# An MLP up-projection by seven products of half depth instead of eight, in blocks of 256 units

## What was changed

It takes 2 strips of 128 units as a block, so there are 16 blocks. The first two are computed as before. In the other 14, the two chunks of 384 tokens go through a scheme of seven products: a pair of strips by two halves of the depth is a 2x2 matrix of weights, two halves of the depth by two chunks a 2x2 matrix of activations. Seven products of half the depth (4 steps of 3 matmuls of 384 columns), of blocks and of sums of blocks, give the four results after additions. The sums of the activations (t1 to t4) are made once, during the two plain blocks; the sums of the weights (S1 to S4) in every block by GpSimd, with their high parts by ScalarE; the results are added by VectorE from PSUM into the SBUF tile mix and squared there. The chunk of 320 tokens (PA, PB) is computed as before, and the down-projection takes 2 pieces of w_down per block, with its tiles in another order.

```diff
-FI = 4
+FI = 2
 NBLK = FF // (FI * P)
+PLAIN = 2
+FAST = NBLK - PLAIN
+HK = KD // 2
+HD = HK * P
...
+DOWN_ORDER = (6, 7, 3, 4, 5, 0, 1, 2, 8)
+UP_ORDER = ((0, 1, 2), (2, 1, 0))
...
+                    [("wd_hi", [P, FI, D], F32R), ("wd_lo", [P, FI, D], F32R),
+                     ("ff_hi", [P, FI, D], F32R), ("ff_lo", [P, FI, D], F32R),
+                     ("t2_hi", [P, HK, CH], F32R), ("t2_lo", [P, HK, CH], F32R),
+                     ("t3_hi", [P, HK, CH], F32R), ("t3_lo", [P, HK, CH], F32R),
+                     ("t4_hi", [P, HK, CH], F32R), ("s2_hi", [P, HD], F32R)],
...
+        P1, PA, P2, P6, P5, PB, P7, P3, P4 = range(1, 10)
+        S_A, S_B, S_1, S_2, S_3, S_4, S_D0, S_D1 = range(1, 9)
+        F_A, F_11, F_B, F_22, F_12, F_21 = range(1, 7)
+        M_11, M_U2, M_U4, M_U3, M_22, M_12, M_21 = range(1, 8)
+        UP0, FF0, EV0 = 6 * PLAIN, 6 * PLAIN, 6 * PLAIN
...
+            def fast(s, last):
+                sp.wait_ge(sum_lo, 8 * s + S_3)
+                sp.dma_start(raw[:, 1, :], wdown_v[s * FI + PLAIN * FI, :, :]).then_inc(raw_in[1], 16)
+                sp.wait_ge(sum_lo, 8 * s + S_4)
+                sp.dma_start(raw[:, 0, :], wdown_v[s * FI + PLAIN * FI + 1, :, :]).then_inc(raw_in[0], 16)
...
+            def sum_part(piece, count, dst, src, high):
+
+                pool.wait_ge(sum_hi, count + piece)
+                pool.tensor_tensor(dst, src, high.bitcast(F32), ALU.subtract).then_inc(sum_lo, 1)
+
+            def next_weights(count, sums):
+                sum_part(S_A, count, w_lo[:, 0, :], raw[:, 0, :], w_hi[:, 0, :])
+                sum_part(S_B, count, w_lo[:, 1, :], raw[:, 1, :], w_hi[:, 1, :])
+                a11, a12, a21, a22 = raw[:, 0, 0:HD], raw[:, 0, HD:D], raw[:, 1, 0:HD], raw[:, 1, HD:D]
+                pool.wait_ge(sum_lo, count + S_B)
+                pool.tensor_tensor(a22, a21, a22, ALU.add).then_inc(sum_w, 1)
+                pool.wait_ge(sum_w, sums + 1)
+                pool.tensor_tensor(a21, a11, a21, ALU.subtract).then_inc(sum_w, 1)
+                pool.wait_ge(sum_w, sums + 2)
+                pool.tensor_tensor(a11, a22, a11, ALU.subtract).then_inc(sum_w, 1)
+                pool.wait_ge(sum_w, sums + 3)
+                pool.tensor_tensor(a12, a12, a11, ALU.subtract).then_inc(sum_w, 1)
+                sum_part(S_1, count, s1_lo[:, :], a22, s1_hi[:, :])
+                sum_part(S_2, count, s2_lo[:, :], a11, s2_hi[:, :])
+
+            def fast(s, last):
+                sum_part(S_3, 8 * s, w_lo[:, 0, 0:HD], raw[:, 1, 0:HD], w_hi[:, 0, 0:HD])
+                sum_part(S_4, 8 * s, w_lo[:, 0, HD:D], raw[:, 0, HD:D], w_hi[:, 0, HD:D])
+                sum_part(S_D0, 8 * s, wd_lo[:, 0, :], raw[:, 1, :], wd_hi[:, 0, :])
+                sum_part(S_D1, 8 * s, wd_lo[:, 1, :], raw[:, 0, :], wd_hi[:, 1, :])
...
+            def square_high(f, i, c, buf, s):
+
+                act.wait_ge(r2_done, 6 * s + FF0 + f)
+                act.activation(ff_hi[:, i, c * CH:(c + 1) * CH], mix[:, buf, :], ACT.Copy).then_inc(ffhi_done, 1)
+
+            def fast(s, last):
+                act.wait_ge(up_done, 9 * s + UP0 + P1)
+                act.activation(mix[:, 0, :], ps[:, 1, 0:CH], ACT.Copy).then_inc(p1_copied, 1)
+                relu_out(0, 2, 1, 0, PA, 1, s)
+                act.wait_ge(sum_w, 4 * s + 2)
+                act.activation(w_hi[:, 0, 0:HD], raw[:, 1, 0:HD], ACT.Copy).then_inc(sum_hi, 1)
+                act.wait_ge(up_done, 9 * s + UP0 + P2)
+                act.wait_ge(sum_w, 4 * s + 4)
+                act.activation(w_hi[:, 0, HD:D], raw[:, 0, HD:D], ACT.Copy).then_inc(sum_hi, 1)
+                square_high(F_11, 0, 0, 2, s)
+                act.wait_ge(raw_in[1], 32 * s + RAW0 + 32)
+                act.activation(wd_hi[:, 0, :], raw[:, 1, :], ACT.Copy).then_inc(sum_hi, 1)
+                act.wait_ge(fflo_done, 6 * s + FF0 + F_11)
+                relu_out(1, 2, 2, 0, PB, 2, s)
+                act.wait_ge(raw_in[0], 32 * s + RAW0 + 32)
+                act.activation(wd_hi[:, 1, :], raw[:, 0, :], ACT.Copy).then_inc(sum_hi, 1)
+                square_high(F_22, 1, 1, 1, s)
+                square_high(F_12, 0, 1, 3, s)
+                square_high(F_21, 1, 0, 0, s)
...
+            def down(b, last):
+                for p, t in enumerate(DOWN_ORDER):
+                    dve.wait_ge(tile_done, NT * b + NT + p + 1)
+                    add_tile(t, 6 if p % 2 == 0 else 4, GATED * b + GATED + p, gt_s2)
+                    if last and p > 0:
+                        final(p - 1)
+                if last:
+                    final(NT - 1)
+
+            def positive_square(buf, s, m):
+
+                r = mix[:, buf, :]
+                dve.wait_ge(mixed, 7 * s + m)
+                dve.scalar_tensor_tensor(out=r, in0=r, scalar=0.0, in1=r, op0=ALU.max, op1=ALU.mult).then_inc(r2_done, 1)
+
+            def plus(dst, buf, bank, s, product, after):
+
+                dve.wait_ge(up_done, 9 * s + UP0 + product)
+                if after > 0:
+                    dve.wait_ge(mixed, 7 * s + after)
+                dve.tensor_tensor(mix[:, dst, :], mix[:, buf, :], ps[:, bank, 0:CH], ALU.add).then_inc(mixed, 1)
+
+            def low(i, c, buf, s, f):
+
+                dve.wait_ge(ffhi_done, 6 * s + FF0 + f)
+                low_out(i, c, mix[:, buf, :])
+
+            def fast(s, last):
+                square_low(0, 2, 1, 6 * s + FF0 + F_A)
+                dve.wait_ge(p1_copied, s + 1)
+                plus(2, 0, 2, s, P2, 0)
+                positive_square(2, s, M_11)
+                plus(0, 0, 3, s, P6, 0)
+                low(0, 0, 2, s, F_11)
+                plus(3, 0, 1, s, P5, M_U2)
+                square_low(1, 2, 2, 6 * s + FF0 + F_B)
+                plus(0, 0, 4, s, P7, M_U4)
+                plus(1, 0, 1, s, P5, M_U3)
+                positive_square(1, s, M_22)
+                plus(3, 3, 2, s, P3, M_22)
+                positive_square(3, s, M_12)
+                low(1, 1, 1, s, F_22)
+                plus(0, 0, 3, s, P4, M_12)
+                positive_square(0, s, M_21)
+                low(0, 1, 3, s, F_12)
+                low(1, 0, 0, s, F_21)
                 if last:
                     dve.wait_ge(gf_in, 16)
...
+            def down(b, evac, count, ready):
+                for p, t in enumerate(DOWN_ORDER):
+                    pe.wait_ge(rmw_done, NT * b + NT + max(p - 1, 0))
+                    if p == 1:
+                        pe.wait_ge(evac, count)
+                    tile_product(t, 6 if p % 2 == 0 else 4, FI,
+                                 lambda k: (ff_hi[:, k, t * P:(t + 1) * P], ff_lo[:, k, t * P:(t + 1) * P]),
+                                 lambda k: ready(p, k), lambda k: (wd_hi[:, k, :], wd_lo[:, k, :]))
+
+            def product(bank, width, weights, operand, ks):
+
+                out = ps[:, bank, 0:width]
+                for k in ks:
+                    (wh, wl), (xh, xl) = weights(k), operand(k)
+                    mm(out, wh, xh, start=(k == ks[0]), stop=False)
+                    mm(out, wh, xl, start=False, stop=False)
+                    last = mm(out, wl, xh, start=False, stop=(k == ks[-1]))
+                last.then_inc(up_done, 1)
...
+            x_1 = columns(x11)
+            x_2 = lambda k: (act_hi[:, k, 0:CH], act_lo[:, k, 0:CH])
+            x_22 = columns(x22)
+            x_rest = lambda k: (act_hi[:, k, 2 * CH:TOK], act_lo[:, k, 2 * CH:TOK])
+            t_1 = columns(x12)
+            t_2, t_3 = columns((t2_hi, t2_lo)), columns((t3_hi, t3_lo))
+            t_4 = lambda k: (t4_hi[:, k, :], t4_lo[k // (HK // 2)][:, k % (HK // 2), :])
+
+            def fast(s, first):
+                pe.wait_ge(sum_lo, 8 * s + S_A)
+                product(1, CH, strip_wa, x_1, low_k)
+                product(0, CW[2], strip_wa, x_rest, all_k)
+                product(2, CH, strip_wa, x_2, high_k)
+                pe.wait_ge(sum_lo, 8 * s + S_2)
+                if first:
+                    pe.wait_ge(t2_lo_done, 1)
+                    pe.wait_ge(t1_lo_done, 1)
+                product(3, CH, s2_w, t_2, low_k)
+                pe.wait_ge(p1_copied, s + 1)
+                product(1, CH, s1_w, t_1, low_k)
+                pe.wait_ge(up_evac, 2 * s + EV0 + 1)
+                product(0, CW[2], strip_wb, x_rest, all_k)
+                pe.wait_ge(sum_lo, 8 * s + S_3)
+                pe.wait_ge(rmw_done, NT * s + NT * PLAIN + NT - 1)
+                if first:
+                    pe.wait_ge(t3_lo_done, 1)
+                product(4, CH, strip_wa, t_3, low_k)
+                pe.wait_ge(sum_lo, 8 * s + S_4)
+                pe.wait_ge(mixed, 7 * s + M_11)
+                product(2, CH, lambda k: strip_wa(k + HK), x_22, low_k)
+                pe.wait_ge(mixed, 7 * s + M_U2)
+                if first:
+                    pe.wait_ge(t4_lo_done, 2)
+                product(3, CH, lambda k: strip_wb(k + HK), t_4, low_k)
+
+                def ready(p, k):
+                    if p == 0:
```

(233 more changed lines are left out.)

115 lines of the change are left out of this document (53 added, 62 removed).

## The computation

```python
x = x + gt_m * mix
h2 = rms_norm(x, g_ffn[l]) * (1 + sc_f) + sh_f
ff = jnp.square(jax.nn.relu(jnp.einsum('btd,df->btf', h2, w_up[l])))
x = x + gt_f * jnp.einsum('btf,fd->btd', ff, w_down[l])
y = rms_norm(x, g_final)
```

## Baseline

| | before |
|---|---|
| median of 3 runs | 1247.21 us (1244.15 to 1249.67) |
| profiled execution: its time, its span | 1247.88 us, 1246.1 us |
| granted TensorE clock, mean over the span | 0.977 of full speed |
| TensorE busy | 1195.4 us (96%) |
| VectorE busy | 721.6 us (58%) |
| ScalarE busy | 386.5 us (31%) |
| GpSimd busy | 335.4 us (27%) |

### Profiler output for the unedited kernel

One profiled execution on the slowest core, in us unless ns is written; L12 is line 12 of the kernel. 1 busy time (PEld: TensorE's weight loads), 2 busy tenths in 40 slices (PEclk: granted clock), 3 DMA queues, 4 the chain that ended last, 5 costly groups with the idle time before them and its releaser, 6 DMA issues.

```text
span 1246.1 us, 16242 instructions
## 1 busy us (share of the span) xinstructions
PE 1195.4 (96%) x6255; PEld 1073.5 (86%) x6255; DVE 721.6 (58%) x843; ACT 386.5 (31%) x682; POOL 335.4 (27%) x203
## 2 busy tenths in 40 slices
PE   6799999999899998999999999999999999999996
PEld 2589999978688888989989989989989989988985
DVE  2759999987896655344444445445445445345357
ACT  4742433423962434302402402302302301301322
POOL 0227788533421103203203202202301301301300
PEclk9799999999979999999999999999999999999998
DMA  9524334402515102201201201201201201201112
GB/s 296 182 68 119 102 103 122 123 25 68 172 34 178 34 1 70 66 1 51 69 17 42 76 17 34 84 17 34 84 17 34 84 17 34 84 17 34 50 48 96
DMA packets 80811, 87.36 MB, mean 70 GB/s; under 512 B 3816, under 2 KB 61440, under 8 KB 80771
## 3 DMA queue, kind: packets, MB, share of 16 engines
q1 hardware_dynamic: 78949, 85.82, 22.2%
q10 hardware_dynamic: 1822, 1.00, 0.3%
HBM read 81.72 MB, written 5.08 MB: 70 GB/s over the span
## 4 chain that ended last, share of the span: by engine, by line
PE 76%; issue 11%; DVE 7%; ACT 3%; DMA 2%; DVEq 1%; SPq 1%; ACTq 0%
PE ps L1683 11%; PE ps L1528 11%; PE ps L1686 11%; PE ps L1684 11%; PE ps L1530 11%; PE ps L1529 11%; DVE ps L1180 2%; DMA ada<-in_w_ada 2%; PE ps L1536 1%; PE ps L1628 1%; PE ps L1690 1%; PE ps L1689 1%; PE ps L1440 0%; PE ps L1656 0%; DVE act_lo L1125 0%
## 5 line engine op out<-in xcount | busy, mean ns | idle before, releaser
L1528 PE MATMUL ps<-act_hi,w_hi 128*128 128x384 f32 (+1 forms) x1152 | 379.8, 330 | 8.8 <-POOL w_lo L410 4.6
L1530 PE MATMUL ps<-act_hi,w_lo 128*128 128x384 f32 (+1 forms) x1152 | 377.2, 327 | 0.0
L1529 PE MATMUL ps<-act_lo,w_hi 128*128 128x384 f32 (+1 forms) x1152 | 377.0, 327 | 0.0
L1528 PEld LDWEIGHTS ps<-act_hi,w_hi 128*128 128x128 f32 x1152 | 217.5, 189 | 11.9 <-issue 5.3
L1529 PEld LDWEIGHTS ps<-act_lo,w_hi 128*128 128x128 f32 x1152 | 217.3, 189 | 1.9
L1530 PEld LDWEIGHTS ps<-act_hi,w_lo 128*128 128x128 f32 x1152 | 217.4, 189 | 0.0
L410 POOL TENSOR_TENSOR wb_lo<-raw,wb_hi 128x1024 fp32r<-128x1024 f32 x40 | 99.3, 2489 | 434.5 <-ACT wb_hi L609 428.5
L410 POOL TENSOR_TENSOR w_lo<-raw,w_hi 128x1024 fp32r<-128x1024 f32 x48 | 118.0, 2460 | 356.2 <-ACT w_hi L609 277.2
L1328 DVE TENSOR_TENSOR ps<-ps,gt_p 128x1024 f32<-128x1024 f32 x72 | 88.7, 1232 | 206.9 <-PE ps L1686 206.8
L1683 PE MATMUL ps<-wb_hi 128*128 128x512 f32 x512 | 199.4, 389 | 1.1 <-ACT gt_s L909 1.1
L1684 PE MATMUL ps<-wb_lo,wb_hi 128*128 128x512 f32 x512 | 199.2, 389 | 0.0
(11 more groups left out here) (230 smaller groups left out, 1282.5 us busy)
## 6 DMA issues: line engine op xcount, KB each, us to landing
raw<-in_w_up SPq DMA_DIRECT2D x32, 512.0 KB, 4.0
raw<-in_w_down SPq DMA_DIRECT2D x32, 512.0 KB, 3.3
raw_ada<-in_w_ada SPq DMA_DIRECT2D x24, 512.0 KB, 4.1
ada<-in_w_ada SPq DMA_DIRECT2D x8, 1024.0 KB, 14.9
x<-in_x_prompt SPq DMA_DIRECT2D x16, 512.0 KB, 8.6
raw<-in_w_in SPq DMA_DIRECT2D x16, 512.0 KB, 5.2
raw<-in_w_out SPq DMA_DIRECT2D x8, 512.0 KB, 3.4
ada_late<-in_w_ada SPq DMA_DIRECT2D x8, 512.0 KB, 4.7
```

Of the source, the lines that this page charges most:

```text
L1528: mm(out, wh, xh, start=(k == 0), stop=False)
L1529: mm(out, wh, xl, start=False, stop=False)
L1530: last = mm(out, wl, xh, start=False, stop=(k == KD - 1))
```

## A guess before measuring

The prediction took TensorE to bound the MLP, with VectorE idling between its matmuls. Its terms, -29 + 11 + 3 + 9 = -6 us, gave about 1241 us; leaning lower, it expected 1239 us, between 1223 and 1260 us.

## Timing with the edit

The kernel now needs 1.2% more time.

The changed kernel takes 1262.01 us (median; 1261.31 to 1264.2), the kernel before 1248.44 us in the same comparison. The recorded ratio is 1.0123, with a 95% interval of 1.0106 to 1.014: slower (the two medians divided give 1.0109). The profiled execution has a span of 1259.7 us where the one before had 1246.1 us, 13.6 us more.

The account below looks back on a forecast made before the run.

Parts of the forecast that it names:

- one term of its sum: Two plain blocks: making the operand sums there was estimated to cost 3 us.
- -29 + 11 + 24 + 9: Whole kernel, us: matmuls saved -29, fast-block stalls 11, plain-block operand sums (forecast 3, here 24), final norm in last block 9.
- one operation of 1.53 us: Earlier profile: a VectorE operation between SBUF tiles beside a GpSimd operation, cited to show that such operations can wait.
- The saving: Up-projection of 14 fast blocks: seven half-depth products, 14.6 us, replace four passes, 16.6 us; 2.08 us less each, 29 in all.
- 0.8 us of stall: Fast blocks: estimated TensorE stall per block from VectorE's lateness, 11 us in all.
- the up-projection's dense work: End of the up phase: VectorE has some 6 us of sums, squares and low parts, which can wait for GpSimd.
- the handshake of the down-projection: Fast blocks: 2.72 us of matmuls against 2.49 us of VectorE per tile; about 0.2 us spare, any lateness stalls TensorE.
- The last block: Last down-projection: with the final norm a tile takes VectorE 3.87 us, uncovered by 2.72 us of matmuls; costs about 9 us.
- The forecast's rival on the slow side: Every down phase: VectorE late by 2.5 us or more; 14 blocks lose 35 us, near 1265 us; slower by over 0.5% 0.20.

## Afterwards

### Why the prediction was wrong

It forecast 1239 us (1223 to 1260), faster; measured were 1262 us, 1.2% slower. The main cause is one term of its sum: the making of the activation sums during the first two blocks, which still compute the plain way, was put at 3 us, and those blocks lost 23.9 us. With 24 in place of 3 the forecast's own sum, -29 + 11 + 24 + 9, gives +15 us; the span grew by 13.6 us.

- **What fails.** The prediction knew that a VectorE operation between SBUF tiles can wait for GpSimd, from one operation of 1.53 us, and looked for the harm in the fast blocks. For the two plain blocks it allowed 3 us, without asking what runs on VectorE while GpSimd makes its sums of 1536 columns, 3.7 us apiece, without a pause. The squares and low parts that the first down-projection needs do: each waited for the GpSimd operation that it met (0.2 to 0.6 us became 1.8 to 3.9 us), and so did the three operations of VectorE's own sum t3 ahead of them (3.2 to 4.9 us instead of 1.75). TensorE waited 17.3 us for them. Its granted clock was 0.50 of full speed, 1.2 GHz, in the long wait, and the six matmuls on either side of it started about 0.43 us apart instead of 0.23 us. The kernel before had time for such waits, since its first down-projection came after four strips and not after two.
- **What shows it.** With GpSimd's sums begun after those squares, and its low parts of weights made ahead of them, the kernel took 1240.75 us, 21 us less than the changed kernel's 1262.01 us, and the first 512 units lost 3.0 us against the kernel before. With VectorE's t3 moved behind the first down-projection and GpSimd left alone it still took 1258.63 us. With GpSimd's sums cut into pieces of 384 columns at the same place it took 1245.52 us: so the length of GpSimd's single instruction sets how long VectorE waits.
- **The page that bears on it.** The Trainium skill, "SBUF — State Buffer", section "Who interferes with whom", says that a VectorE instruction with two SBUF inputs contends with a GpSimd instruction that reads SBUF. The same page of the Trainium skill, section "SBUF: two separate sides", says that the pair of ports which the two engines share is an exclusive lock, held for a whole instruction. The traces agree: VectorE's squares and low parts ended 0.1 to 0.5 us after the GpSimd operation that they met. The Trainium skill, in the section "Who interferes with whom", also says that a VectorE instruction with at most one SBUF input, outside the two-port modes, does not contend. Here too the traces agree: the gating beside GpSimd's sums took 1.23 us, as without them.
- **The saving was right.** The seven products run at the pace that was read from the kernel before: 2.08 to 2.11 us each, forecast 2.08. A block of 256 units was to gain 2.08 us less 0.8 us of stall; it gained 47.32 - 46.07 = 1.25 us, 16.2 us in the 13 blocks before the last.
- **The loss inside the fast blocks had the right size and partly another reason.** The prediction expected VectorE to come late out of the up-projection's dense work, and added that the handshake of the down-projection (a tile's matmuls wait until VectorE is done with the tile two before) had about 0.2 us to spare. VectorE did not come late, but in one of the 14 blocks: in the block read it sat idle for 0.39 us before the first gating. The loss is in the handshake itself, 2.81 us a tile for 2.72 us of matmuls and 2.49 us of VectorE, about 0.7 us in eight tiles; that the estimate of 0.8 us fits is in part luck. This is read from the trace and no run took it away.
- **The last block** was to lose 9 us, since VectorE applies the final norm there. It lost 7.1 us against the other fast blocks (5.9 us against 256 units of the kernel before): seven tiles at 3.79 instead of 2.81 us are 6.9 us. This too is read from the trace alone.
- **The forecast's rival on the slow side** named 1265 us, near what came, but by VectorE coming late into every down phase. It was late into the first two, the plain ones, and only the first cost much (the second 1.4 us). So a nearby number is no support for that mechanism.

With the one term put right the rest of the sum stands: with GpSimd's sums later the span is 3.0 - 16.3 + 5.9 = -7.4 us against the kernel before, where the prediction had -6 us (the medians differ by 5.8 us).

### What to carry to other kernels

Before giving GpSimd a long chain of operations between SBUF tiles, list what VectorE has to do between SBUF tiles in that stretch: each such operation waits for the rest of the GpSimd instruction that it meets and then takes its own time, so small ones on the critical path pay the most for their size. Put the chain beside VectorE work that has an operand in PSUM, or cut it into short instructions; here either was worth 16 to 21 us. And cost the preparation of a scheme as carefully as its steady state: 13 blocks that each saved 1.25 us were outweighed by one stall ahead of them.

### What the runs showed of the hardware that was not expected

VectorE's operations between SBUF tiles were not slowed by a factor but served in turn with GpSimd's, one to one. Beside GpSimd instructions of 2.7 to 3.8 us, operations of 64 to 384 columns, 0.2 to 0.6 us by themselves, all took 2.7 to 3.9 us; 1536 columns, 1.75 us by themselves, took 3.97 us beside an instruction of 2.40 us. GpSimd pays too when VectorE's operation is long: its two operations of 768 columns beside t3 took 6.41 us together, and 3.65 us where they ran beside the gating.
